# Gated linear attention: building each level by widening decayed queries and keys in place

### Which function is being tuned?

```python
def gla_chunkwise(q, k, v, log_a):     # once forward, once on the flipped sequence
    # S_t = diag(alpha_t) S_{t-1} + k_t^T v_t, o_t = q_t S_t, alpha = exp(log_a)
    b = cumsum(log_a)
    s[t, u] = sum_d q[t, d] * k[u, d] * exp(b[t, d] - b[u, d])     # u <= t
    o = s @ v
...
la_fw = log_sigmoid(lr_fw @ w2[0] + gb[0]) / 16.0
o_fw = gla_chunkwise(q_b, k_b, v_b, la_fw)
o_bw = flip(gla_chunkwise(flip(q_b), flip(k_b), flip(v_b), flip(la_bw)))
y_b = silu(b_r) * head_rms_norm(o_fw + o_bw, gla_norm)
```

### What was edited?

The cumulated sums, their copies in PSUM and the exponentials per level go. ScalarE takes one exponential of the log decays per direction and head pair (`fade1`). For each `cc` one array `decayed[cc]` holds four rows of 512: keys, queries, queries, keys, for the two directions. After a level, `level_widen` multiplies the halves of it that leave their block by the decay of the neighbouring block, in place, and `fades` for the next level come from products of neighbouring pairs. As this is in place, it waits until TensorE has read the level. For levels 2 to 7 ScalarE gathers the keys of the two directions into `keyM` (`key_mix`). On VectorE `level_take(lev)` now comes behind `level_widen(lev)`, in the same turn of the loop. Banks, gate projections and transposes stay.

```diff
+            def key_mix(cc, lev):                       # ScalarE
+                h = 2 ** (lev - 1)
+                act.wait_ge(sig("keys_wide"), cc * 8 + lev - 1)
+                mixed = walk(decayed[cc], slice(0, P), 0, [[2 * h, S // (2 * h)], [3 * S + h, 2], [1, h]])
+                run(keyM[:, lev % 2, :].rearrange("p (n two h) -> p n two h", two=2, h=h), mixed, ACT.Copy)\
+                    .then_inc(sig("keys_mixed"), 1)
...
             for cc in range(2):
                 for lev in range(1, 10):
-                    if (cc, lev) != (1, 1):
-                        level_exp(cc, lev)
+                    if 2 <= lev <= 7:
+                        key_mix(cc, lev)
...
                 for lev in range(10):                   # TensorE
                     if 1 <= lev <= 8:
                         gate_half(("a_o", "b_r")[cc], (lev - 1) // 2, (lev - 1) % 2)
-                    if lev > 0:
-                        pe.wait_ge(sig("level_qk"), cc * 9 + lev)
+                    if lev == 1:
+                        pe.wait_ge(sig("level_one"), cc + 1)
+                    elif lev > 1:
+                        pe.wait_ge(sig("level_qk"), cc * 8 + lev - 1)
+                    if 2 <= lev <= 7:
+                        pe.wait_ge(sig("keys_mixed"), cc * 6 + lev - 1)
...
                     if cc == 1 and lev in (1, 3, 5, 7):
                         turn_head(lev // 2)
...
+            def level_one(cc):                          # VectorE
+                dve.wait_ge(sig("first_fade"), 4)
+                tt(decayed[cc][:, 1:3, :], qkB[:, 0, cc, :].unsqueeze(1).broadcast_to([P, 2, S]), fade1[:, :, cc, :],
+                   ALU.mult).then_inc(sig("level_one"), 1)
...
+                def level_widen(lev):
+                    half, every = 2 ** (lev - 1), slice(0, P)
+                    for hh in range(2):
+                        tile_wait(dve, TILE0[f"lev{cc}_{lev}"] + hh)
+                    if lev == 1:
+                        dve.wait_ge(sig("keys_copied"), cc + 1)
                     else:
-                        for d in range(2):
-                            gone_wait(dve, TILE0[f"decay{cc}"] + d)
-                    tt(qkL[:, lev % 2, :, :], arg[:, lev % 2, :, :], qkB[:, :, cc, :], ALU.mult)\
-                        .then_inc(sig("level_qk"), 1)
+                        dve.wait_ge(sig("fades"), cc * 7 + lev - 1)
+                    src = faded(lev)
+                    def widen(first, across, fade, apart):
+                        own = walk(decayed[cc], every, first, [[2 * half, S // (2 * half)], [across + half, 2], [1, half]])
...
+                        return tt(own, own, by, ALU.mult)
+                    widen(0, 3 * S, 1, -1).then_inc(sig("keys_wide"), 1)
+                    widen(S, S, 0, 1).then_inc(sig("level_qk"), 1)
+                    if lev < 8:
+                        two = src.rearrange("p d (n two) -> p d n two", two=2)
+                        tt(faded(lev + 1), two[:, :, :, 0], two[:, :, :, 1], ALU.mult).then_inc(sig("fades"), 1)
...
-                if cc > 0:
-                    level_arg(cc, 1)
+                level_take(0)
                 for lev in range(1, 10):
                     if lev in (3, 5, 7, 9):
                         i = (lev - 3) // 2
                         scaled((gateO, gateR)[cc][:, i, :], TILE0[("a_o", "b_r")[cc]] + i)
-                    if lev < 7:
-                        level_arg(cc, lev + 1)
-                    if lev >= 2:
-                        level_take(lev - 2)
-                    level_apply(lev)
+                    if lev < 9:
+                        level_widen(lev)
+                    if lev < 8:
+                        level_take(lev)
+                    if (cc, lev) == (0, 9):
+                        level_one(1)
                     if cc == 1 and lev in (2, 4, 6, 8):
                         h = lev // 2 - 1
                         n = TILE0["y_turn"] + h
                         tile_wait(dve, n)
                         dve.wait_ge(sig("gate_act"), h + 1)
                         stt(psum(n)[:, :], psum(n)[:, :], v("mnorm", h), gateO[:, h, :], ALU.mult, ALU.mult)\
                             .then_inc(sig("head_out"), 1)
                     if cc == 1 and lev in (3, 5, 7, 9):
                         h = (lev - 3) // 2
                         n = TILE0["y_turn"] + h
                         dve.wait_ge(sig("y_hi"), h + 1)
                         free(tt(actL[:, h, :], psum(n)[:, :], actH[:, h, :].bitcast(F32), ALU.subtract), n)
```

More of the change, by code:

```diff
@@ L141 @@
 for _c in range(2):
-    TILES += [(f"decay{_c}", 2)]
-    OWN_BANKS[f"decay{_c}"] = [4, 5]
     for _l in range(10):
@@ L223 @@
         TILE_DONE[_t] = ("unit", POS[_n, _i // _per] + 1)
-    elif _n not in ("conv", "decay0", "decay1"):
+    elif _n != "conv":
         _others += 1
@@ L314, in program @@
         qkA = at("qkA", [P, 4, S], offset=o)
-        arg = at("arg", [P, 2, 2, S], offset=o); o += 4 * KB2
+        run0 = at("run0", [P, 4, S], offset=o); o += 4 * KB2
         qkB = at("qkB", [P, 2, 2, S], offset=o); o += 4 * KB2
         VA = at("VA", [P, NB, 4, P + 1], offset=o)
-        qkL = at("qkL", [P, 2, 2, S], offset=o); o += 8256
+        run1 = at("run1", [P, 4, S], offset=o); o += 8256
+        decayed = (run0, run1)
         gateO = at("gateO", [P, 4, S], offset=o)
@@ L334, in program @@
         yrt = at("yrt", [P, 16], offset=o); o += 64
-        middle = at("middle", [P, 2, 4, 3], offset=o); o += 128
         assert o <= TOP, (o, TOP)
@@ L339, in program @@
         PM = [PM0, PM1]
-        cumF = at("cumF", [P, 4, S + 1], offset=mix_at + 4 * KB2)
+        fade1 = at("fade1", [P, 2, 2, S], offset=mix_at + 4 * KB2)
         o = act_at
@@ L351, in program @@
         W2 = at("W2", [32, 2, 256], offset=o); o += KB2
-        ones512 = at("ones512", [P, S], offset=o); o += KB2
         gT = at("gT", [48, S], offset=o); o += KB2
+        fades = at("fades", [P, 2, S], offset=o); o += 2 * KB2
+        keyM = at("keyM", [P, 2, S], offset=o); o += 2 * KB2
         YB = at("YB", [P, 4, S], offset=act_at + 4 * KB2)
@@ L463, in psum, with walk @@
             return bank[BANK[n]]
+        def walk(t, rows, first, dims):
+            a = t[rows, 0, 0:1]
+            return bass.AP(a.tensor, a.offset + first, [list(a.ap[0])] + [d for d in dims if d[1] > 1])
         def conv_out_tile(c_):
@@ L934, in _ @@
                                 n = tile0 + (2 * hh + half if lev == 9 else hh)
-                                q_, k_ = (qkB[rows, 0, cc], qkB[rows, 1, cc]) if lev == 0 else \
-                                    (qkL[rows, lev % 2, 0], qkL[rows, lev % 2, 1])
+                                own = slice(j * P, j * P + P)
+                                both = decayed[cc]
                                 if lev == 9:
                                     to = psum(n)[:, (j % 2) * 256:(j % 2) * 256 + 256]
-                                    of = q_[:, 256 * (1 - half):256 * (1 - half) + 256]
-                                else:
-                                    i = j ^ 1 if lev == 8 else j
-                                    to, of = psum(n)[:, j * P:j * P + P], q_[:, i * P:i * P + P]
-                                last = mm(to, k_[:, j * P:j * P + P], of, start=True, stop=True)
+                                    of = both[rows, 2 - half, 256 * (1 - half):256 * (1 - half) + 256]
+                                    key = both[rows, 3 * half, own]
+                                elif lev == 8:
+                                    to, of = psum(n)[:, own], both[rows, 2 - j % 2, (j ^ 1) * P:(j ^ 1) * P + P]
+                                    key = both[rows, 3 * (j % 2), own]
+                                else:
+                                    h = 2 ** (lev - 1) if lev > 0 else 0
+                                    to = psum(n)[:, own]
+                                    of = walk(both, rows, S + j * P, [[2 * h, 64 // h], [S + h, 2], [1, h]]) \
+                                        if lev > 0 else qkB[rows, 0, cc, own]
+                                    key = keyM[rows, lev % 2, own] if lev > 1 else qkB[rows, 1, cc, own]
+                                last = mm(to, key, of, start=True, stop=True)
                                 if j == (2 * half + 1 if lev == 9 else NB - 1):
@@ L1462, in decay, with first_fade @@
                 free(last, n)
+            def first_fade(i):
+                act.wait_ge(sig("log_a_made"), i + 1)
+                run(fade1[:, 1 - i // 2, i % 2, :], zc[:, :], ACT.Exp, scale=1.0 / 16).then_inc(sig("first_fade"), 1)
             def log_gate(i):
@@ L1468, in log_gate @@
                 if i > 0:
-                    act.wait_ge(sig("log_a_used"), i)
+                    first_fade(i - 1)
                 free(run(zb[:, :], psum(n)[:, :], ACT.Identity, bias=v("gla_b", i)), n)
@@ L1482, in _ @@
                 elif i > 4:
+                    if i == 5:
+                        first_fade(3)
```

(55 more changed lines are left out.)

### What does the profiler show before the change?

How to read it: one execution, slowest core, us unless ns; L and a number is a source line. 1 busy time by engine, 2 the same in 40 slices (tenths; PEclk the granted TensorE clock), 3 DMA queues, 4 the chain that set the end, 5 groups by cost and what they waited for, 6 DMA issues and landing times.

```text
span 2081.3 us, 25439 instructions
## 1 busy us (share of the span) xinstructions
PE 2022.6 (97%) x9358; PEld 1627.3 (78%) x9358; DVE 1000.3 (48%) x1572; ACT 603.5 (29%) x1137; POOL 1442.6 (69%) x721
## 2 busy tenths in 40 slices
PE   8999889999999999999999999999999999999997
PEld 6777667888888788787888888877668788888886
DVE  4457637323433699454732331464556474223134
ACT  5346434211113425413210110225651322101011
POOL 7522366788776777882987778687669378787773
PEclk9999999999999999999999999999999999999998
DMA  5311233233323245320333223223003123232321
GB/s 169 108 38 51 72 101 97 91 103 100 98 88 108 88 133 171 102 98 28 102 101 101 92 91 104 79 94 104 23 21 102 60 80 94 95 103 95 101 81 61
DMA packets 56040, 188.79 MB, mean 91 GB/s; under 512 B 6144, under 2 KB 7936, under 8 KB 55840
## 3 DMA queue, kind: packets, MB, share of 16 engines
q1 hardware_dynamic: 51744, 180.75, 26.7%
q10 hardware_dynamic: 4192, 6.58, 1.0%
HBM read 183.37 MB, written 2.10 MB: 89 GB/s over the span
## 4 chain that ended last, share of the span: by engine, by line
PE 84%; DVE 10%; POOL 2%; issue 2%; ACT 1%; DMA 0%; SPq 0%; DVEq 0%; POOLq 0%; ACTq 0%
PE bank L624 25%; PE bank L626 24%; PE bank L625 24%; DVE bank L2363 4%; PE bank L1253 2%; PE bank L1023 1%; DVE ssq L1953 1%; POOL wH L567 1%; PE bank L864 1%; PE bank L1267 1%; PE bank L1002 1%; PE bank L1283 1%; POOL wL L570 1%; DVE qkL L2248 1%; PE bank L943 1%
## 5 line engine op out<-in xcount | busy, mean ns | idle before, releaser
L567 POOL TENSOR_TENSOR wH<-raw,zero 128x1024 fp32r<-128x1024 f32 (+1 forms) x304 | 578.2, 1902 | 444.5 <-PE bank L626 434.7
L570 POOL TENSOR_TENSOR wL<-raw,wH 128x1024 fp32r<-128x1024 f32 (+1 forms) x304 | 724.9, 2385 | 23.9
L624 PE MATMUL bank<-hnH,wH 128*128 128x512 f32 (+1 forms) x1464 | 579.3, 396 | 21.2 <-POOL wL L561 7.7
L625 PE MATMUL bank<-hnL,wH 128*128 128x512 f32 (+1 forms) x1464 | 572.4, 391 | 0.0
L626 PE MATMUL bank<-hnH,wL 128*128 128x512 f32 (+1 forms) x1464 | 572.2, 391 | 0.0
L624 PEld LDWEIGHTS bank<-hnH,wH 128*128 128x128 f32 (+1 forms) x1464 | 275.0, 188 | 90.1 <-DVE hnL L1960 16.0
L626 PEld LDWEIGHTS bank<-hnH,wL 128*128 128x128 f32 (+1 forms) x1464 | 275.0, 188 | 59.9 <-issue 0.7
L625 PEld LDWEIGHTS bank<-hnL,wH 128*128 128x128 f32 (+1 forms) x1464 | 275.2, 188 | 59.3 <-issue 2.1
L624 PE MATMUL bank<-actH,wH 128*128 128x512 f32 x784 | 307.3, 392 | 0.0
L626 PE MATMUL bank<-actH,wL 128*128 128x512 f32 x784 | 305.1, 389 | 0.0
L625 PE MATMUL bank<-actL,wH 128*128 128x512 f32 x752 | 292.5, 389 | 0.0
(11 more groups left out here) (355 smaller groups left out, 2479.8 us busy)
## 6 DMA issues: line engine op xcount, KB each, us to landing
raw<-weights SPq DMA_DIRECT2D x315, 512.0 KB, 3.5
raw<-weights SPq DMA_DIRECT2D x28, 384.0 KB, 2.9
XT<-x_t SPq DMA_DIRECT2D x8, 256.0 KB, 6.4
XT<-x_t ACTq DMA_DIRECT2D x1, 2048.0 KB, 9.1
out<-MIX ACTq DMA_DIRECT2D x8, 256.0 KB, 2.2
qkO<-qkA SPq DMA_DIRECT2D x4, 256.0 KB, 4.1
memT<-mem_t ACTq DMA_DIRECT2D x1, 1024.0 KB, 5.6
KC<-KC ACTq DMA_DIRECT2D x3, 256.0 KB, 4.0
```

The source lines that it names most:

```text
L567: nc.gpsimd.tensor_tensor(wH[:, slot, 0:w], raw[:, slot, 0:w], nothing.broadcast_to([P, w]), ALU.add)\
L570: nc.gpsimd.tensor_tensor(wL[:, slot, 0:w], raw[:, slot, 0:w], wH[:, slot, 0:w].bitcast(F32), ALU.subtract).then_inc(split, 1)
L624: mm(out_, aH, bH, start=first, stop=False)
L625: mm(out_, aH, bL, start=False, stop=False)
```

### How fast was the old version?

| | |
|---|---|
| time, median of 3 runs | 2082.31 us (2080.88 to 2086.98) |
| profiled execution, its own time | 2083.03 us |
| span | 2081.3 us |
| TensorE busy | 97% |
| VectorE / ScalarE / GpSimd busy | 48% / 29% / 69% |
| chain that ended last | TensorE 84%, VectorE 10% |
| 149 to 255 us | the levels |

### Faster or slower?

The edit cost 2.1% of the run time.

The changed kernel takes 2127.1 us (median of 4 runs, 2125.2 to 2128.7) against 2082.6 us before: ratio 1.0211, 95% interval 1.0194 to 1.0229, that is 44.5 us slower. The profiled execution took 2125.15 us with a span of 2123.3 us.

A forecast was written before the change was run, and what follows sets the result against it. TensorE, busy 97% of the span, was taken to set the time. A 4 us gain, 18.6 us of bank stalls in `cc` 1 and 13 us of lower clock summed to about +28 us: 2110 us, range 2095 to 2124.

The forecast's parts named there:

- the price of widening in the waits before the gate projections: `cc` 1, VectorE: two half-size products widening keys and queries, together about 1.2 us, inside each 4.2 us stall.
- the forecast of "slower": Whole kernel: VectorE's new order in `cc` 1 makes TensorE wait; about +28 us, chance of slower 0.88.
- The gap before the transposes: `cc` 1 after levels 3, 5 and 7: bank 7 comes free behind widening and merge, a stall of 3.5 us.
- The gap before the gate projections: `cc` 1 after levels 2, 4 and 6: bank 6 comes free only after `scaled`, a stall of 4.2 us.
- Level 9: The last level, counted in `cc` 0 within the about 4 us gained at first level, two waits and last level.
- The clock: TensorE after six gaps of about 4 us: idle time lowers the granted clock, 13 us more (0 to 27).
- The gain in the first group of levels: `cc` 0: the new chain fits; about 4 us gained at the first level, two waits and the last level.
- The way to the other side: `cc` 1: banks free before the claims, TensorE's pace, about 9 us of waits vanish, 2073 us; chance of faster 0.07.

### Why was the prediction right in its cause and too low in its size?

The forecast was 2110 us, in a range of 2095 to 2124 us; the changed kernel took 2127.1 us, 44.5 us more than before and above the range. The step that failed is the price of widening in the waits before the gate projections.

**The main cause of the 44.5 us is that TensorE waits for two PSUM banks which VectorE frees too late.** Widening a level in place must wait for that level's matmuls, and on VectorE the reading of the gate tile (bank 6) and of the transposes (bank 7) stands behind widening and merging. In the second group of levels (`cc` 1) TensorE waited 22.7 us for the first bank and 10.5 us for the second, three times each. With alternating banks for both, and nothing else changed, the kernel took 2092.3 us instead of 2127.1 us. This was the step on which the forecast of "slower" rested, and it held.

**The gap before the transposes** (TensorE's wait for bank 7, three times) was put at 3.5 us and measured 3.59, 3.48 and 3.46 us: right.

**The gap before the gate projections** (TensorE's wait for bank 6, three times) was put at 4.2 us and measured 8.85, 6.93 and 6.88 us. This is the term that failed. It took the two products of widening at 1.2 us, half-sized copies of one that took 1.21 us in the profile before. At levels 2, 4 and 6 they took 3.63, 4.05 and 4.05 us, and at level 2 the small product for the next level's decays (`fades`) took 2.56 us, because the end of a gate tile frees a weight unit, GpSimd then starts splitting the next one into a high and a low part, and VectorE's products of two SBUF operands wait for it. In the profile before, the product that was copied took 2.40, 2.00 and 3.33 us where it started behind a part of GpSimd's splitting that was still running, so the price could have been read there:

```profile
231.80 2.39 POOL L570 TENSOR_TENSOR wL<-raw,wH 128x1024 fp32r<-128x1024 f32 x1
231.94 3.33 DVE L2248 TENSOR_TENSOR qkL<-arg,qkB 128x1024 f32<-128x1024 f32 x1
```

With the splitting put behind the widening the products of levels 4 and 6 took 1.29 us, the gaps 5.0, 4.2 and 4.1 us, and the kernel 2111.4 us. Three gaps at 4.2 us are 12.6 us; they were 22.7 us, 10.1 us more. The forecast's sum was 27.6 us and the two profiled executions lie 42.1 us apart. Of these 14.5 us the gaps are 10.1, level 9 is 2.2, the clock 1.4 and the stretch ahead of the levels 2.4 us; the first group of levels and the work behind the levels take back 0.8 and 0.9 us. The last 2.4 us, up to the 44.5 us between the medians, are not in these two executions.

**Level 9** was counted among the gains of the first group and had no term in the second. There TensorE's wait before it doubled, from 2.1 to 4.3 us, for the same reason; it was 1.5 us with the splitting moved.

**The clock** was put at 13 us, by rows in which 2 us of idle time had been followed by the 1.2 GHz level. TensorE's busy time for the same instructions in that stretch grew by 14.4 us, at a mean granted clock of 0.72: right in size, though the range of 0 to 27 us was wide and the gaps were longer than forecast. With the splitting put behind the widening, so with gaps close to the forecast's, it grew by 57.20 - 45.85 = 11.4 us.

**The gain in the first group of levels** was put at about 4 us and measured 4.8 us: there the gate tiles alternate between two banks, and the same VectorE code ran at TensorE's pace, one level per 4.04 us.

**The stretch ahead of the levels** had no term in the forecast and lost 2.4 us. ScalarE now takes the first exponentials between the gates' other work, and TensorE waited three times for it (changed kernel, waits ahead of the levels):

```profile
PE bank L627 <- ACT zb L1489: 1.5, 3, 0.5
```

The kernel before has no such wait there. The granted clock also fell to 0.83 in ten of these microseconds. The five other profiles with the changed code have the same 1.5 us. In four of them the clock fell too and the levels began at 151.9 to 154.8 us; in the one without a fall they began at 150.24 us, 1.3 us later than before the change. What makes the clock fall there was not tested.

**The way to the other side** that the forecast named (banks free in time, about 9 us of waits gone, 2073 us) needed both a change of banks and a change of GpSimd's order; with both the kernel took 2079.7 us, no measurable difference to before (ratio 0.9990, 0.9976 to 1.0004).

### What carries over to other kernels?

When a step is made in place, look at what stands behind it in its engine's program: an operation that frees a buffer for another engine is delayed by the new wait, even if it has nothing to do with the step. Price that row up to the operation that frees the buffer, and look whether buffers freed by the same change (here two PSUM banks) can take the pressure off. Take an operation's duration from the rows in which its neighbours run as they will after the change, not from the shortest row.

### What did the runs show of the hardware?

A VectorE product of two SBUF operands that starts while a part of GpSimd's splitting runs makes no headway until that part ends. At level 6 of the changed kernel the splitting's second part ended at 257.74 + 2.67 = 260.41 us and the second product at 256.91 + 4.05 = 260.96 us, 0.55 us later; the same product takes 0.69 us with nothing beside it. At level 4 it was 0.55 us too, at level 8 0.54 us.

```profile
256.91 4.05 DVE L2234 TENSOR_TENSOR run<-run,fades 128x512 f32<-128x512 f32 x2 [7.28 <-PE bank L957]
257.74 2.67 POOL L573 TENSOR_TENSOR wL<-raw,wH 128x1024 fp32r<-128x1024 f32 x1
```

In the kernel before, the product of twice the size started 0.14, 1.07 and 1.48 us behind a part of the splitting, took 3.33, 2.40 and 2.00 us, and each time ended 1.07 or 1.08 us after that part. A product that started first was hardly slowed; GpSimd was, with 3.21 us instead of 2.40:

```profile
241.70 1.29 DVE L2248 TENSOR_TENSOR qkL<-arg,qkB 128x1024 f32<-128x1024 f32 x1
...
241.99 3.21 POOL L570 TENSOR_TENSOR wL<-raw,wH 128x1024 fp32r<-128x1024 f32 x1
```

At level 6 of the changed kernel GpSimd's second part paid too: it took 2.67 us, and 2.37 us with the splitting put behind the widening. The masked merge, which reads PSUM and one SBUF operand, is not slowed; in the kernel before two of them took 1.39 us across the two parts of a splitting (the first ended at 211.56 us), against 1.37 us at 216.97 us, with nothing beside them. The product behind them waited, with 2.40 us:

```profile
211.46 1.39 DVE L2263 COPY_PREDICATED Pd<-MASK,bank 128x512 f32<-128x512 int32 x2
...
211.65 2.40 POOL L570 TENSOR_TENSOR wL<-raw,wH 128x1024 fp32r<-128x1024 f32 x1
...
212.72 2.40 DVE L2248 TENSOR_TENSOR qkL<-arg,qkB 128x1024 f32<-128x1024 f32 x1
```

The Trainium skill, page "SBUF — State Buffer", section "Who interferes with whom", says that the two engines share a pair of ports as an exclusive lock, that a VectorE instruction with two SBUF inputs contends with a GpSimd instruction that reads SBUF, and that one with at most one SBUF input, outside the two-port performance modes, does not. The traces of this case agree: 4.05 against 1.29 us for the first, 1.39 against 1.37 us for the second.

The blocked time counts as busy time of VectorE in the profile, so it shows in an operation's mean duration and not as a wait: in the second group of levels the same 51 operations kept VectorE busy for 42.84 us, and for 30.88 us with the splitting moved and the banks alternating.
